# Half of a depthwise convolution's taps move from VectorE to GpSimd in a two-block transformer kernel

## The chip, the cores and the metric

One core of a Trainium2 chip runs the whole program. TensorE (PE) multiplies, its weights are loaded beside it (PEld). VectorE (DVE) and ScalarE (ACT) work element by element and read the accumulator memory, PSUM; GpSimd (POOL) works on SBUF only; SyncE (SP) issues the DMAs. The metric is the device time of one execution in microseconds. A measurement of this kernel tells a change of about 0.3% (7 us) from none.

## What is computed

Two blocks of two layers each, 256 tokens x and 256 context tokens, 1024 wide. Layers 1 and 2 are attention, pooling and Fourier mixing with a gated feed-forward part. Layers 3 and 4 are the second block; the part that the change touches is its convolution branch:

```
def conformer_conv(u, w_dw, b_dw, ln_g, ln_b):
    a, g = u[..., :CONV_WIDTH], u[..., CONV_WIDTH:]      # 512 channels each
    z = a * jax.nn.sigmoid(g)
    pad = CONV_K // 2                                     # CONV_K = 31
    z = lax.conv_general_dilated(z, w_dw[:, None, :].astype(z.dtype), window_strides=(1,),
                                 padding=[(pad, pad)], dimension_numbers=('NWC', 'WIO', 'NWC'),
                                 feature_group_count=CONV_WIDTH) + b_dw
    return jax.nn.silu(layernorm(z, ln_g, ln_b))

def merge_branches(...):
    y_conv = conformer_conv(...) @ w_conv_out
    y_attn = attn @ w_attn_out
    g = jax.nn.sigmoid(gate_logits + b_gate)
    return (g_conv * y_conv + g_attn * y_attn) @ w_out
```

Beside it stands attention with 8 heads, each the difference of two softmax maps. Layer 3 does this for x and for the context (512 columns), layer 4 for x alone (256 columns of queries and convolution, 512 of keys).

## The kernel before

All activations lie with channels on the 128 partitions and tokens along the columns. Every weight block of 8 x 128 x 128 is streamed from memory by SP into one of four buffers (raw); ACT copies it to w_hi in a rounded format (L1582), DVE subtracts to get the rest w_lo (L1852, the "split"), and PE does three products for each 128 x 128 tile: w_lo with the high part of the activations, w_hi with the low and with the high part (L1443 to L1445). ACT and DVE run three blocks ahead of PE. A plan written out in Python (plan()) puts steps in one list; each engine walks that list and emits its share, so the order of steps is the order in every engine's queue, and semaphores hold the engines together.

In layers 3 and 4 the attention runs head by head. While PE does the blocks for the next head's q, k and v, DVE and ACT do the current head's softmax: DVE takes maxima (L2123, L2127), ACT the exponentials (L1745), DVE joins the two maps (e_t, L2148), PE transposes them (L1525) and multiplies with v (L1543). DVE also rotates q and k (L2022 to L2041, L2089, L2090), scales k (L2096) and scales the heads' outputs (L2163 to L2179).

The convolution is spread between these. The 512 channels are four tiles. Tile t's gate and value blocks are multiplied to the padded input z_pad (L1978, the "gated product"); tiles 0 and 1 come ahead of head 0, tile 2 in head 0 and tile 3 in head 1. From there each tap is one DVE instruction into z_sum: the first a product plus the bias (L2190, TENSOR_SCALAR), the other 30 a product added to the sum (L2193, SCALAR_TENSOR_TENSOR). z_pad and z_sum are parts of the tile stage. The plan's conv_taps(count) always takes the tile with the fewest taps done, and taps_due() spreads what is left evenly over the slots up to the end of head 6. There conv_add (step lna, L2199 to L2201) adds the four tiles for the layer norm; its mean, variance and scaling follow in head 7, beside eight gate blocks. The gates' sigmoids (ACT, L1651) go to gate_t and to buffers of q, k and v that are free by then.

```
                        if j == 0:
                            wait(dve, s.glu[t])
                            nc.vector.tensor_scalar(dst, src, w, col(s.layer, "b_dw", t), ALU.mult, ALU.add).then_inc(S["tap_done"], 1)
                        else:
                            dve.wait_ge(S["tap_done"], before)
                            nc.vector.scalar_tensor_tensor(out=dst, in0=src, scalar=w, in1=dst, op0=ALU.mult, op1=ALU.add)\
                                .then_inc(S["tap_done"], 1)
```

POOL does only the pooling windows of layers 1 and 2 (L1817 to L1828), at 57 to 79 and 644 to 658 us.

Of the kernel before, what the change touches and what calls it, by code (L numbers as in the profile page):

```python
# [22 lines left out]
ALU = mybir.AluOpType  # L23
# [5 lines left out]
NX = 256  # L29
# [14 lines left out]
ADA_BANKS = 3  # L44
LAYERS = 4
UNITS_IN = (1, 2, 2, 2, 2, 2)
LAM_INIT = [0.8 - 0.6 * float(np.exp(-0.3 * i)) for i in range(2)]


# [50 lines left out]
def plan():  # L100
# [36 lines left out]
    def after(name):  # L137
        return name, c.get(name, 0)
# [653 lines left out]
    def layer_second(layer, seam, ada_head=()):  # L792
# [8 lines left out]
        def conv_taps(count):  # L801

            todo = []
            for _ in range(count):
                left = [t for t in range(len(glu)) if glu[t].role == "glu" and taps_done[t] < CONV_K]
                if not left:
                    break
                t = min(left, key=lambda t: (taps_done[t], t))
                before_it = tap_value[t]
                tap_value[t] = signal("tap_done")[1]  # L810
                todo.append((t, taps_done[t], before_it))
                taps_done[t] += 1
            if todo:
                step("tap", todo=todo, n=n, layer=layer, glu=[g.rel for g in glu])

        def taps_due(slots, per_head):

            left = 4 * CONV_K - sum(taps_done)
            return left if slots == 1 else max(0, -(-(left - 2 * 3 * slots // per_head) // slots))

        def conv_gate(t):
# [4 lines left out]
        def conv_value(t):  # L826
            g = glu[t]
            glu[t] = w("w_ca", t, n, "glu", other=g, free=last.get(("cz", 0)))
            last["sgl", g.qg] = glu[t].rel

        def conv_pair(t):
            conv_gate(t)
# [5 lines left out]
        def conv_add():  # L838
            s = step("lna", n=n, layer=layer)
            s.taps = after("tap_done")  # L840
            state["sum"] = signal("ln_sum")

        def conv_mean():
# [100 lines left out]
        def conv_gate_of(m):  # L944
            def go():
                s = w("w_gt", m, n, "sig", tile=m)
                s.qg, s.qg_free = take("gate", 4, None)
                if m in (1, 2, 3):
                    s.qg_free = last[("qT", "kT", "v")[m - 1], 0]
                s.qg += 2  # L950
                conv_gates.append(s)
            return go
# [175 lines left out]
def build(nc, xin, ctx2, vec, cvec, lamv, wsmall, const, stream, out):  # L1128
# [5 lines left out]
    with ExitStack() as ctx:  # L1134
# [106 lines left out]
        def col(layer, name, j=0, n=1):  # L1241
# [2 lines left out]

        names = """wb_done part_done out_act out_dve hi_ready lo_ready ada_used mods_read mods_ready square_done square_added
            aux_ready aux_read guess_ready rstd_done xn_ready xc_ready xh_ready act_ready qk_ready windows_done pt_ready pt_read
            scores_done max_ready score_exp p_ready pv_done mix_ready lin_hi hid_hi relu_done half_out tap_done o_ready
            o_mean o_guess ox_ready ox_hi ln_sum ln_sq ln_x ln_h s_done ln_done vec_in cond_in lam_in const_in ctx2_in small_in stored part_mods
            silu_ready turn_ready turn_read dve_seq act_seq pool_seq bank_zero lam_ready sum_exp q_guess q_norm conv_ready""".split()
        S = {n: ctx.enter_context(nc.semaphore(n)) for n in names}  # L1250
# [548 lines left out]
        @block.gpsimd  # L1799
        def _(pool):  # L1800
            chain = [0]

            def link(ins):
                chain[0] += 1
                ins.then_inc(S["pool_seq"], 1)
                pool.wait_ge(S["pool_seq"], chain[0])

            for s in steps:
                if s.kind != "windows":
                    continue  # L1810
                ns = s.n // NX
                pool.wait_ge(S["const_in"], 32)
                wait(pool, s.ready)
                for i in range(2):
                    u = p_in[:, i, 0:ns, :]
                    a, b = p_sum[0][:, 0:ns, :], p_sum[1][:, 0:ns, :]
                    link(nc.gpsimd.tensor_tensor(a[:, :, 1:prow], u[:, :, 0:prow - 1], u[:, :, 1:prow], ALU.add))  # L1817
                    link(nc.gpsimd.tensor_tensor(b[:, :, 2:prow - 1], a[:, :, 1:prow - 2], a[:, :, 3:prow], ALU.add))
                    top, bottom = a, b
                    if i == 1:  # L1820
                        link(nc.gpsimd.tensor_tensor(a[:, :, 4:prow - 3], b[:, :, 2:prow - 5], b[:, :, 6:prow - 1], ALU.add))
                        link(nc.gpsimd.tensor_tensor(b[:, :, 8:prow - 7], a[:, :, 4:prow - 11], a[:, :, 12:prow - 3], ALU.add))
                    for g, t in enumerate((top, bottom)):
                        rows = slice(HD * g, HD * g + HD)
                        for h in range(ns):
                            dst = p_out[rows, i, h * NX:(h + 1) * NX]
                            link(nc.gpsimd.tensor_tensor(dst, t[rows, h, PPAD:PPAD + NX], inv[rows, i, :], ALU.mult))
                            ins = nc.gpsimd.tensor_tensor(dst, dst, u[rows, h, PPAD:PPAD + NX], ALU.subtract)  # L1828
                            if (i, g, h) == (1, 1, ns - 1):
                                ins.then_inc(S["windows_done"], 1)  # L1830
                            else:
                                link(ins)
# [3 lines left out]
        def _(dve):  # L1836
# [48 lines left out]
            for s in steps:  # L1885
# [296 lines left out]
                elif s.kind == "tap":  # L2182
                    for t, j, before in s.todo:
                        n = s.n // NX
                        src = z_pad[:, t, 0:n, j:j + NX]
                        dst = z_sum[:, t, 0:s.n].rearrange("p (s n) -> p s n", n=NX)
                        w = col(s.layer, "w_dw", t * CONV_K + j)
# [7 lines that stand above are left out]
                elif s.kind == "lna":  # L2195
                    z = [z_sum[:, t, 0:s.n] for t in range(4)]
                    a = z_sq[:, 0, 0:s.n]
                    dve.wait_ge(S["tap_done"], s.taps[1])
                    link(nc.vector.tensor_tensor(a, z[0], z[1], ALU.add))  # L2199
                    link(nc.vector.tensor_tensor(a, a, z[2], ALU.add))  # L2200
                    nc.vector.tensor_tensor(a, a, z[3], ALU.add).then_inc(S["ln_sum"], 1)  # L2201
                elif s.kind == "lnc":
                    dve.wait_ge(S["aux_ready"], s.made.aux_value)
                    for t in range(4):
                        z = z_sum[:, t, 0:s.n]
                        ins = nc.vector.scalar_tensor_tensor(out=z, in0=aux[:, 0:s.n], scalar=-1.0 / 512, in1=z,
                                                             op0=ALU.mult, op1=ALU.add)
                    ins.then_inc(S["aux_read"], 1)
                elif s.kind == "lnv":
                    a = z_sq[:, 0, 0:s.n]  # L2210
                    for t in range(1, 4):
                        dve.wait_ge(S["ln_sq"], s.made.sqs[1] - 3 + t)
                        ins = nc.vector.tensor_tensor(a, a, z_sq[:, t, 0:s.n], ALU.add)
                        if t < 3:
                            link(ins)
                    ins.then_inc(S["ln_sum"], 1)
                elif s.kind == "lnx":
                    wait(dve, s.norm_done)

                    def zn(t):  # L2220
                        nc.vector.tensor_tensor(z_sq[:, t, 0:s.n], z_sum[:, t, 0:s.n], aux[:, 0:s.n], ALU.mult).then_inc(S["ln_x"], 1)

                    def zlo(t):
                        dve.wait_ge(S["ln_h"], s.h0 + t + 1)
                        nc.vector.tensor_tensor(conv_lo[:, t, 0:s.n], z_sq[:, t, 0:s.n],
                                                conv_hi[:, t, 0:s.n].bitcast(F32), ALU.subtract).then_inc(S["conv_ready"], 1)

                    zn(0)
                    for t in range(1, 4):
                        zn(t)  # L2230
                        zlo(t - 1)
                    zlo(3)
                elif s.kind == "merge":
                    wait(dve, s.xh)
                    nc.vector.tensor_tensor(act_lo[:, s.m, 0:s.n], merged[:, s.m, 0:s.n], act_hi[:, s.m, 0:s.n].bitcast(F32),
                                            ALU.subtract).then_inc(S["act_ready"], 1)
# [158 lines left out]
```

## Time and profile before

| what | value |
|---|---|
| runs, median (lowest to highest) | 2384.16 us (2380.02 to 2387.83) |
| profiled execution, span of its instructions | 2381.0 us |
| PE busy | 2312.4 us, 97% |
| DVE busy | 1349.6 us, 57% |
| ACT busy | 1077.6 us, 45% |
| POOL busy | 33.5 us, 1% |
| mean granted TensorE clock | 0.992 |

For the profiled execution the span is the time that is known; the runs' median is 3.2 us above it. Busy shares are means over stages with different limits: the convolution is in layers 3 and 4, at about 989 to 1271 and 1886 to 2062 us, and how full each engine is there is read from windows of those stretches. A busy PE is not PE at its peak, since matmuls are pipelined and their ends modelled.

### The profile page before, as it was taken

The numbers are of one execution on the slowest core, as the hardware profiler recorded it, in microseconds if no ns is written. First come the engines' busy times: TensorE is split into PE (matmuls) and PEld (weight loads), VectorE is DVE, ScalarE is ACT, GpSimd is POOL, SyncE is SP. The second block draws the span as 40 slices with busy tenths as digits, with TensorE's granted clock in tenths as the row PEclk, the third lists the DMA queues.
The fourth block names the chain that finished last, engine by engine and source line by source line (L and its number), as shares of the span: only waits on it lengthen the run. The fifth ranks groups of instructions, "written<-read, shape, count | busy, mean of one in ns | idle before, by whom it ended". The sixth has DMA issues, their size and how long they took to land.

```text
span 2381.0 us, 36140 instructions
## 1 busy us (share of the span) xinstructions
PE 2312.4 (97%) x14230; PEld 1894.7 (80%) x14230; DVE 1349.6 (57%) x2393; ACT 1077.6 (45%) x2066; POOL 33.5 (1%) x40
## 2 busy tenths in 40 slices
PE   8999999999889999999999999999999999999999
PEld 6658878778857999777667788888888887798888
DVE  5454432333646767577886434534434778756776
ACT  4343422223545555545556423522323765655543
POOL 0300000000100000000000000000000000000000
PEclk9999999999999999999999999999999999999999
DMA  8473333333365555255554322222222222154554
GB/s 312 169 272 110 98 115 124 115 126 105 107 230 178 195 177 179 92 197 191 196 207 151 106 97 84 85 98 98 97 95 92 89 89 72 58 164 151 188 184 151
DMA packets 95319, 335.97 MB, mean 141 GB/s; under 512 B 10672, under 2 KB 12720, under 8 KB 95024
## 3 DMA queue, kind: packets, MB, share of 16 engines
q1 hardware_dynamic: 95152, 333.67, 41.3%
q8 instruction: 114, 1.87, 0.3%
q14 instruction: 53, 0.43, 0.1%
HBM read 332.58 MB, written 1.05 MB: 140 GB/s over the span
## 4 chain that ended last, share of the span: by engine, by line
PE 85%; DVE 6%; ACT 5%; issue 2%; DMA 2%; SPq 0%; ACTq 0%; DVEq 0%
PE out L1443 19%; PE out L1444 19%; PE out L1445 19%; PE out L1437 7%; PE out L1441 3%; PE sc L1516 2%; DVE w_lo L1852 2%; DMA raw<-stream 2%; PE pt L1525 1%; PE out L1381 1%; PE pv L1543 1%; ACT w_hi L1582 1%; PE pv L1541 1%; PE pt L1381 1%; PE aux L1341 1%
## 5 line engine op out<-in xcount | busy, mean ns | idle before, releaser
L1443 PE MATMUL out<-act,w_lo 128*128 128x512 f32 (+1 forms) x1816 | 650.3, 358 | 8.8 <-DVE w_lo L1852 3.1
L1582 ACT CAST w_hi<-raw 128x1024 fp32r<-128x1024 f32 (+2 forms) x444 | 453.0, 1023 | 411.5 <-PE out L1445 337.5
L1444 PE MATMUL out<-act,w_hi 128*128 128x512 f32 (+1 forms) x1816 | 637.5, 351 | 0.0
L1445 PE MATMUL out<-act,w_hi 128*128 128x512 f32 (+1 forms) x1816 | 637.1, 351 | 0.0
L1852 DVE TENSOR_TENSOR w_lo<-raw,w_hi 128x1024 fp32r<-128x1024 f32 (+2 forms) x444 | 528.4, 1193 | 126.6 <-ACT w_hi L1582 126.4
L1443 PEld LDWEIGHTS out<-act,w_lo 128*128 128x128 f32 x1816 | 345.5, 190 | 65.3 <-issue 13.3
L1445 PEld LDWEIGHTS out<-act,w_hi 128*128 128x128 f32 x1816 | 345.3, 190 | 45.5
L1444 PEld LDWEIGHTS out<-act,w_hi 128*128 128x128 f32 x1816 | 345.7, 190 | 43.5
L1443 PE MATMUL out<-mix,w_lo 128*128 128x512 f32 (+1 forms) x734 | 261.2, 356 | 1.0 <-DVE mix L2157 1.0
L1444 PE MATMUL out<-mix,w_hi 128*128 128x512 f32 (+1 forms) x734 | 260.1, 354 | 0.0
L1445 PE MATMUL out<-mix,w_hi 128*128 128x512 f32 (+1 forms) x734 | 260.0, 354 | 0.0
L1987 DVE SCALAR_TENSOR_TENSOR x<-out,mods,x 128x256 f32<-128x256 f32 x214 | 98.0, 481 | 250.0 <-PE out L1445 215.5
L1437 PE MATMUL out<-mix,w_hi 128*128 128x512 f32 x452 | 156.1, 397 | 0.9 <-issue 0.9
L1443 PEld LDWEIGHTS out<-mix,w_lo 128*128 128x128 f32 x734 | 138.6, 189 | 22.6 <-issue 2.2
L1445 PEld LDWEIGHTS out<-mix,w_hi 128*128 128x128 f32 x734 | 138.7, 189 | 19.4
L1444 PEld LDWEIGHTS out<-mix,w_hi 128*128 128x128 f32 x734 | 138.7, 189 | 19.3
L2193 DVE SCALAR_TENSOR_TENSOR stage<-stage,vecs 128x512 f32<-128x512 f32 (+1 forms) x240 | 137.5, 613 | 1.7
L1745 ACT ACTIVATE e_t<-sc,smax,rq 128x512 f32<-128x512 f32 (+1 forms) x144 | 100.7, 708 | 55.7 <-DVE smax L2127 55.6
L1961 DVE TENSOR_TENSOR e_t<-e_t,out 128x512 f32<-128x512 f32 (+1 forms) x34 | 20.2, 593 | 176.8 <-PE out L1445 174.5
L1437 PE MATMUL out<-act,w_hi 128*128 128x512 f32 x328 | 115.0, 399 | 2.5 <-DVE w_lo L1852 1.5
L1441 PE MATMUL out<-mix,w_lo 128*128 128x256 f32 x394 | 110.5, 280 | 0.0
L1437 PEld LDWEIGHTS out<-mix,w_hi 128*128 128x128 f32 x452 | 81.5, 188 | 16.6 <-issue 1.4
(281 smaller groups left out, 2883.2 us busy)
## 6 DMA issues: line engine op xcount, KB each, us to landing
raw<-stream SPq DMA_DIRECT2D x604, 512.0 KB, 3.5
raw<-stream SPq DMA_DIRECT2D x16, 384.0 KB, 3.1
raw<-stream SPq DMA_DIRECT2D x16, 256.0 KB, 2.7
x<-xin SPq DMA_DIRECT2D x4, 512.0 KB, 5.7
consts<-const SPq DMA_DIRECT2D x1, 1344.0 KB, 8.2
x<-ctx SPq DMA_DIRECT2D x1, 1024.0 KB, 5.9
out<-x SPq DMA_DIRECT2D x8, 128.0 KB, 1.7
consts<-const SPq DMA_DIRECT2D x1, 320.0 KB, 5.6
```

Source lines behind the costliest of these rows:

```text
L1381: ins = nc.tensor.matmul(ada_bank[32 * q:32 * q + 2, s.half * NX:(s.half + 1) * NX], cv[:, s.layer // 2, s.k, :], u[:, q], start=(s.k == 0 ...
L1437: ins = nc.tensor.matmul(two, wh, both, start=(k == 0), stop=end)
L1441: nc.tensor.matmul(ps, wl, xh, start=False, stop=False)
L1443: nc.tensor.matmul(ps, wl, xh, start=(k == 0), stop=False)
L1444: nc.tensor.matmul(ps, wh, xl, start=False, stop=False)
L1445: ins = nc.tensor.matmul(ps, wh, xh, start=False, stop=(k == s.nk - 1))
L1516: ins = nc.tensor.matmul(scb[h][:, t * n:(t + 1) * n], q_t[rows, it.qslot, queries], k_t[rows, it.kslot, a:b], start=True, stop=True)
L1582: nc.scalar.copy(w_hi[:, number % HL, 0:n], raw[:, place[number] % RAW, 0:n]).then_inc(S["hi_ready"], 1)
L1745: ins = nc.scalar.activation(e_t[:, 2 * it.e + h, cols], scb[h][:, cols], ACT.Exp, scale=rq[:, it.qslot, j:j + 1], bias=smax[:, it.e, at:a ...
L1852: nc.vector.tensor_tensor(w_lo[:, number % HL, 0:n], raw[:, place[number] % RAW, 0:n], w_hi[:, number % HL, 0:n].bitcast(F32), ALU.subtrac ...
L1987: ins = nc.vector.scalar_tensor_tensor(out=x[:, s.m, cols], in0=ps[:, at:at + wide], scalar=mods[:, s.layer, s.gate + s.m, h:h + 1], in1=x ...
L2193: nc.vector.scalar_tensor_tensor(out=dst, in0=src, scalar=w, in1=dst, op0=ALU.mult, op1=ALU.add)\
```

## The change

Tiles 1 and 3 of the convolution leave DVE. As soon as the tile's gated product is done, POOL does all 31 taps of it in one run: the first tap as before, and for each other tap a product into gate_t (TENSOR_SCALAR) and a sum into z_sum (TENSOR_TENSOR), each waiting for the one before. DVE keeps tiles 0 and 2, spread over the same slots. The add of the four tiles waits for both engines, and the first gate's sigmoid, which writes gate_t, waits for that add.

```
+POOL_TILES = (1, 3)
...
-                left = [t for t in range(len(glu)) if glu[t].role == "glu" and taps_done[t] < CONV_K]
+                left = [t for t in range(len(glu)) if glu[t].role == "glu" and t not in POOL_TILES and taps_done[t] < CONV_K]
...
+        def pool_taps(t):
+
+            s = step("ptap", j=t, n=n, layer=layer, glu=glu[t].rel)
+            s.made = signal("pool_product", CONV_K - 1)[1] - CONV_K + 1
+            s.done = signal("pool_tap", CONV_K)[1] - CONV_K
+
...
-            left = 4 * CONV_K - sum(taps_done)
+            left = (4 - len(POOL_TILES)) * CONV_K - sum(taps_done)
...
             last["sgl", g.qg] = glu[t].rel
+            if t in POOL_TILES:
+                pool_taps(t)
...
             s.taps = after("tap_done")
+            s.pool_taps = after("pool_tap")
...
                 s.qg, s.qg_free = take("gate", 4, None)
+                if m == 0:
+                    s.qg_free = state["sum"]
...
             for s in steps:
+                if s.kind == "ptap":
+                    ns = s.n // NX
+                    t = s.j
+                    total = z_sum[:, t, 0:s.n].rearrange("p (s n) -> p s n", n=NX)
+                    product = gate_t[:, 0:s.n].rearrange("p (s n) -> p s n", n=NX)
+                    wait(pool, s.glu)
+                    nc.gpsimd.tensor_scalar(total, z_pad[:, t, 0:ns, 0:NX], col(s.layer, "w_dw", t * CONV_K),
+                                            col(s.layer, "b_dw", t), ALU.mult, ALU.add).then_inc(S["pool_tap"], 1)
+                    for j in range(1, CONV_K):
+                        pool.wait_ge(S["pool_tap"], s.done + j)
+                        nc.gpsimd.tensor_scalar(product, z_pad[:, t, 0:ns, j:j + NX], col(s.layer, "w_dw", t * CONV_K + j),
+                                                None, ALU.mult).then_inc(S["pool_product"], 1)
+                        pool.wait_ge(S["pool_product"], s.made + j)
+                        nc.gpsimd.tensor_tensor(total, total, product, ALU.add).then_inc(S["pool_tap"], 1)
+                    continue
...
                     dve.wait_ge(S["tap_done"], s.taps[1])
+                    dve.wait_ge(S["pool_tap"], s.pool_taps[1])
```

The order of instructions on DVE in one head of layer 4, before: from the rotation of q (turn, q_t) over taps (stage<-stage,vecs) and the maxima (smax) to the means of the head before (o_ms).

```order
L2030 TENSOR_TENSOR turn<-consts,pt 128x256
L2193 SCALAR_TENSOR_TENSOR stage<-stage,vecs 128x256 x3
L2035 TENSOR_TENSOR q_t<-q_t,turn 128x256
L2039 SCALAR_TENSOR_TENSOR q_sq<-q_ms,q_sq 128x4
L2041 SCALAR_TENSOR_TENSOR rq<-q_sq,q_y 128x4
L2193 SCALAR_TENSOR_TENSOR stage<-stage,vecs 128x256 x3
L2123 TENSOR_REDUCE smax<-sc 128x2
L2127 SCALAR_TENSOR_TENSOR smax<-smax,rq 128x2
L2163 SCALAR_TENSOR_TENSOR o_ms<-ssum 128x2
L2164 SCALAR_TENSOR_TENSOR o_ms<-o_ss,o_ms 128x2
```

The same place with the change, whose lines lie 27 further down:

```order
L2057 TENSOR_TENSOR turn<-consts,pt 128x256
L2220 SCALAR_TENSOR_TENSOR stage<-stage,vecs 128x256 x3
L2062 TENSOR_TENSOR q_t<-q_t,turn 128x256
L2066 SCALAR_TENSOR_TENSOR q_sq<-q_ms,q_sq 128x4
L2068 SCALAR_TENSOR_TENSOR rq<-q_sq,q_y 128x4
L2220 SCALAR_TENSOR_TENSOR stage<-stage,vecs 128x256
L2150 TENSOR_REDUCE smax<-sc 128x2
L2154 SCALAR_TENSOR_TENSOR smax<-smax,rq 128x2
L2190 SCALAR_TENSOR_TENSOR o_ms<-ssum 128x2
L2191 SCALAR_TENSOR_TENSOR o_ms<-o_ss,o_ms 128x2
```

The second group has one tap in place of three; nothing else moved, and the fixed group of three in the rotation stayed.

DVE at the add of the four tiles in layer 3, before, with the semaphores that each instruction waits for (mix is the head's output, stage the convolution, smax and w_lo what comes next for PE):

```order
L2179 SCALAR_TENSOR_TENSOR mix<-aux,vecs,mix 128x512 [waits ox_hi]
L2199 TENSOR_TENSOR stage<-stage 128x512 [waits tap_done]
L2200 TENSOR_TENSOR stage<-stage 128x512 [waits dve_seq]
L2201 TENSOR_TENSOR stage<-stage 128x512 [waits dve_seq]
L2123 TENSOR_REDUCE smax<-sc 128x2 [waits scores_done]
L2127 SCALAR_TENSOR_TENSOR smax<-smax,rq 128x2 [waits q_norm,dve_seq]
L1852 TENSOR_TENSOR w_lo<-raw,w_hi 128x1024 [waits hi_ready]
```

And with the change:

```order
L2206 SCALAR_TENSOR_TENSOR mix<-aux,vecs,mix 128x512 [waits ox_hi]
L2227 TENSOR_TENSOR stage<-stage 128x512 [waits pool_tap,tap_done]
L2228 TENSOR_TENSOR stage<-stage 128x512 [waits dve_seq]
L2229 TENSOR_TENSOR stage<-stage 128x512 [waits dve_seq]
L2150 TENSOR_REDUCE smax<-sc 128x2 [waits scores_done]
L2154 SCALAR_TENSOR_TENSOR smax<-smax,rq 128x2 [waits q_norm,dve_seq]
L1879 TENSOR_TENSOR w_lo<-raw,w_hi 128x1024 [waits hi_ready]
```

The order is the same; the first add waits for POOL's taps as well.

POOL, where its program ended before (the pooling windows of layer 2), with the change; the last two rows then go on in turn:

```order
L1854 TENSOR_TENSOR stage<-stage,consts 64x256 [waits pool_seq]
L1855 TENSOR_TENSOR stage<-stage 64x256 [waits pool_seq]
L1827 TENSOR_SCALAR stage<-stage,vecs 128x512 [waits out_dve]
L1831 TENSOR_SCALAR gate_t<-stage,vecs 128x512 [waits pool_tap]
L1834 TENSOR_TENSOR stage<-stage,gate_t 128x512 [waits pool_product]
```

Behind the windows POOL now has two runs of 61 instructions in each of layers 3 and 4.

## Rows read from the trace of the kernel before

**Rows 1.** Windows: us, then busy us (count) of PE, PEld, DVE, ACT, POOL, clock, DMA.

```profile
1001.00:1094.00 93.00, 90.23 (x592) 66.02 (x588) 62.90 (x113) 44.18 (x104) 0.00 (x0) 0.98 0.49 167
1143.00:1177.60 34.60, 34.15 (x255) 23.83 (x253) 28.03 (x55) 18.53 (x52) 0.00 (x0) 1.00 0.59 217
1974.50:1998.50 24.00, 23.19 (x144) 18.48 (x143) 19.99 (x49) 13.34 (x37) 0.00 (x0) 1.00 0.20 67
```

**Rows 2.** Waits of PE at 990 to 1270 us: total us, times, longest.

```profile
PE pt L1525 <- DVE e_t L2148: 3.8, 3, 2.8
```

**Rows 3.** The same at 1890 to 2063 us.

```profile
PE pt L1525 <- DVE e_t L2148: 2.8, 4, 0.8
```

**Rows 4.** Groups of DVE by shape: busy us, mean ns, idle before.

```profile
L1852 DVE TENSOR_TENSOR w_lo<-raw,w_hi 128x1024 fp32r<-128x1024 f32 x412 | 502.5, 1222 | 116.7 <-ACT w_hi L1582 116.5
...
L2193 DVE SCALAR_TENSOR_TENSOR stage<-stage,vecs 128x512 f32<-128x512 f32 x120 | 85.2, 746 | 0.8
...
L2193 DVE SCALAR_TENSOR_TENSOR stage<-stage,vecs 128x256 f32<-128x256 f32 x120 | 52.3, 479 | 0.9
...
L2190 DVE TENSOR_SCALAR stage<-stage,vecs 128x512 f32<-128x512 f32 x4 | 2.2, 546 | 0.1
...
L2190 DVE TENSOR_SCALAR stage<-stage,vecs 128x256 f32<-128x256 f32 x4 | 1.6, 412 | 0.1
```

**Rows 5.** Groups of POOL by shape.

```profile
L1817 POOL TENSOR_TENSOR stage<-stage 128x271 f32<-128x271 f32 x2 | 1.4, 688 | 564.9 <-ACT stage L1640 564.9
...
L1821 POOL TENSOR_TENSOR stage<-stage 128x530 f32<-128x530 f32 x1 | 1.1, 1074 | 0.1
```

**Rows 6.** Timeline of POOL from 57 us: start, us, engine, line, operation.

```profile
60.55 0.75 POOL L1828 TENSOR_TENSOR stage<-stage 64x256 f32<-64x256 f32 x1
61.37 1.61 POOL L1827 TENSOR_TENSOR stage<-stage,consts 64x256 f32<-64x256 f32 x1
...
64.68 0.73 POOL L1828 TENSOR_TENSOR stage<-stage 64x256 f32<-64x256 f32 x1
...
66.30 1.66 POOL L1828 TENSOR_TENSOR stage<-stage 64x256 f32<-64x256 f32 x1
```

**Rows 7.** Timeline of DVE in the same time.

```profile
60.53 0.17 DVE L2050 SCALAR_TENSOR_TENSOR n_r<-n_sq,n_y 128x8 f32<-128x8 f32 x1
60.61 1.77 DVE L1852 TENSOR_TENSOR w_lo<-raw,w_hi 128x1024 fp32r<-128x1024 f32 x1
64.79 0.69 DVE L2096 TENSOR_TENSOR k_t<-qg,aux 128x512 f32<-128x512 f32 x1 [2.41 <-PE aux L1341]
...
67.28 0.97 DVE L2028 TENSOR_TENSOR q_t<-qg,consts 128x256 f32<-128x256 f32 x1
```

**Rows 8.** Timeline of DVE, the first instruction of two heads of layer 4.

```profile
1974.56 0.42 DVE L2028 TENSOR_TENSOR q_t<-qg,consts 128x256 f32<-128x256 f32 x1
...
1998.59 0.42 DVE L2028 TENSOR_TENSOR q_t<-qg,consts 128x256 f32<-128x256 f32 x1
```

**Rows 9.** Timeline of DVE and ACT: tiles 1 and 3, the adds, the first gate.

```profile
1000.50 0.69 DVE L1978 TENSOR_TENSOR stage<-e_t,out 128x512 f32<-128x512 f32 x1 [2.63 <-PE out L1445]
...
1093.29 0.69 DVE L1978 TENSOR_TENSOR stage<-e_t,out 128x512 f32<-128x512 f32 x1 [1.37 <-PE out L1445]
...
1885.81 0.42 DVE L1978 TENSOR_TENSOR stage<-e_t,out 128x256 f32<-128x256 f32 x1 [1.61 <-PE out L1445]
...
2062.43 0.41 DVE L2199 TENSOR_TENSOR stage<-stage 128x256 f32<-128x256 f32 x1
...
2069.10 0.47 ACT L1651 ACTIVATE gate_t<-out,vecs 128x256 f32<-128x256 f32 x1
```

**Rows 10.** Windows of 4 us around a long wait of PE, columns as in rows 1.

```profile
1008.00:1012.00 4.00, 1.59 (x16) 0.33 (x8) 3.29 (x6) 1.84 (x4) 0.00 (x0) 1.00 0.27 78
1012.00:1016.00 4.00, 3.64 (x18) 3.23 (x19) 3.97 (x8) 1.53 (x4) 0.00 (x0) 0.75 0.97 385
1016.00:1020.00 4.00, 4.00 (x16) 3.15 (x15) 3.42 (x7) 2.36 (x7) 0.00 (x0) 0.83 0.16 61
```

More of the change, by code:

```diff
@@ L1246, in build @@
             aux_ready aux_read guess_ready rstd_done xn_ready xc_ready xh_ready act_ready qk_ready windows_done pt_ready pt_read
-            scores_done max_ready score_exp p_ready pv_done mix_ready lin_hi hid_hi relu_done half_out tap_done o_ready
+            scores_done max_ready score_exp p_ready pv_done mix_ready lin_hi hid_hi relu_done half_out tap_done pool_tap pool_product o_ready
             o_mean o_guess ox_ready ox_hi ln_sum ln_sq ln_x ln_h s_done ln_done vec_in cond_in lam_in const_in ctx2_in small_in stored part_mods
```

## The prediction

> **What bounds the kernel now.** I read the windows of the stretches first, then the waits of PE, then the groups of DVE and POOL, then the two engines' timelines side by side. In the stretches where the convolution runs, PE is busy 90.2 of 93.0 us, 34.2 of 34.6 and 23.2 of 24.0 [rows 1]: TensorE sets the time. VectorE is next: 62.9 of 93.0, 28.0 of 34.6 and 20.0 of 24.0 us in the same rows, so it idles 30.1, 6.6 and 4.0 us. What PE waits for from DVE is little: the transposes of the probabilities wait for the normalisation (e_t L2148) 3.8 us in layer 3 and 2.8 us in layer 4 [rows 2, 3]. POOL has no instruction there (0.00 in all of these rows). So a shorter DVE has at most those 6.6 us of waits to give back, while a longer DVE soon becomes the bound: its slack is 6.6 us in a head of layer 3 and 4.0 us in one of layer 4.
>
> **What leaves DVE.** Of 4 x 31 taps a layer, 62 go. A DVE tap costs 746 ns at 512 columns and 479 ns at 256 [rows 4]; three in a row go at about 0.70 and 0.42 us each, as they overlap, and I use these. By the order of the instructions about 13 taps leave the first stretch (9.2 us), 6 a head after that (4.2 us; 18 become 12) and 8 a head in layer 4 (3.4 us; 18 become 10). None lies on PE's path unless DVE is late.
>
> **What POOL does.** 61 instructions a tile: 31 TENSOR_SCALAR and 30 TENSOR_TENSOR, each waiting for the one before, so 122 a layer. A TENSOR_TENSOR took 1.07 us at 530 columns and 0.69 at 271 [rows 5]; I use 1.07 and 0.70. A TENSOR_SCALAR on POOL is in no row. From above: no cheaper than a TENSOR_TENSOR, 1.07 and 0.70. From below: on DVE the TENSOR_SCALAR tap takes 546 and 412 ns where the two-tensor tap takes 746 and 479 [rows 4], 0.73 and 0.86 of it; the same ratio on POOL gives 0.78 and 0.60. Nothing excludes 1.5 times the upper value, 1.60 and 1.05, so I keep that for the range. I take the middle, 0.93 and 0.65; a mean POOL instruction is then 1.00 us in layer 3 and 0.675 in layer 4. Tile 1 is ready when its gated product ends, at 1001 and 1886 us; tile 3 of layer 3 at 1094; the sum that needs them runs at 2062 in layer 4 [rows 9].
>
> **The price: two engines that take turns.** The trace shows POOL beside DVE around 57 to 68 us. A 64x256 POOL instruction takes 0.73 us alone and 1.61 and 1.66 when a DVE w_lo split runs [rows 6]. The w_lo split took 1.77 us instead of 1.22, and the product of q with the rope table (L2028) 0.97 instead of 0.42 [rows 4, 7, 8]: each 0.55 longer, which is the POOL instruction less 0.2. Both read two tensors from SBUF. The k_t product (L2096), which reads one from PSUM, kept its 0.69 beside a running POOL instruction, which kept its 0.73 [rows 6, 7]. So the two never run together where DVE reads two SBUF tensors; L2028 had been issued right behind the split and still let POOL's waiting instruction pass first. A POOL that always has its next instruction ready therefore puts one of its own between two such DVE instructions, and each turn costs DVE a POOL instruction less 0.2: 0.80 us in layer 3, 0.475 in layer 4. Only very short ones (0.17 us) pass in pairs, as at 60.53 [rows 7].
>
> **The sum.** Turns are counted from the DVE timeline: every instruction with two SBUF inputs, the short ones at half, less those that follow a PSUM read.
> 1. Layer 3, tile 1 (1001 to 1094). 52 such instructions without taps, 25 of them short, and 20 taps: 55 turns. 55 x 0.80 = 44.0, less 9.2 for the taps that left, less 30.1 idle: +4.7.
> 2. Layer 3, tile 3. A head has 12 long and 14 short ones and 12 taps: 30 turns. 30 x 0.80 = 24.0, less 4.2, less 6.6 idle: +13.2 on 34.6 us. Beside these 30 POOL gets about 5 more through while DVE reads PSUM, so 61 instructions last 1.75 heads: +23.1.
> 3. Layer 4. A head has 10 long and 12 short ones and 10 taps: 26 turns. 26 x 0.475 = 12.4, less 3.4, less 4.0: +5.0 on 24.0 us [rows 1, 8]. With some 6 more beside them, 122 instructions last 3.8 heads: +19.0.
> 4. PE now waits some microseconds in one piece. After such a wait at 1009.6 (PE busy 1.59 of 4 us) the granted clock is 0.75 and 0.83 in the next two stretches of 4 us [rows 10], that is, part of the time at 1.2 instead of 2.4 GHz: 1.0 + 0.7 = 1.7 us lost. Once in each of 5.5 lengthened heads: +9.4. This could also be nothing.
> 5. When POOL is done, the later heads have fewer DVE taps and PE's short waits go: of 6.6 us, about half lies there: -3.
> Sum: 4.7 + 23.1 + 19.0 + 9.4 - 3 = +53 us, on a profiled span of 2381.0. The median of the runs, 2384.2, lies 3.2 above that span; I take the same around the new one: **2437 us**.
> With TENSOR_SCALAR at 0.78 and 0.60 the turns cost 0.725 and 0.45: 0.6 + 19.2 + 16.3 + 9.4 - 3 = +42. At 1.60 and 1.05 they cost 1.135 and 0.675: 23 + 41 + 39 + 9.4 - 3 = +109, that is 2493.
>
> **Costed at nothing.** The adds of the four tiles (L2199) now also wait for POOL; behind them in DVE's queue stand the next head's maxima (L2123) and splits, and PE waits for both. In layer 4 POOL has from 1886 to 2062 for 122 instructions, 1.44 us each [rows 9]. A turn of DVE lasts 0.45 there: 20.0 us busy in a head, less 3.4 for taps and 4.8 that read PSUM or one tensor, over 26. With its own 0.675 POOL needs 1.13, so it is done first. The first gate's sigmoid (ACT, gate_t L1651) now waits for those adds, because POOL's products live in gate_t; at 2069.10 it comes some 5 us behind their end [rows 9]. If the adds were late, it and ACT's splits and copies behind it would be late with them. SP's queue does not move.
>
> **Rivals.**
> - *A cheap product, 2417 us.* The two POOL rows lie on a line of 0.29 us and 1.47 ns a column [rows 5]. If half of the slope is the second tensor, a TENSOR_SCALAR costs 0.67 and 0.48, a turn 0.67 and 0.39, and the sum is 0 + 16.3 + 10.4 + 9.4 - 3 = +33. 15%. The Trainium skill (GPSIMD Engine Reference, Engine selection) calls one-input GpSimd instructions roughly line-rate and sends two-input ones to VectorE; 512 columns at its 1.2 GHz and the 0.29 would be 0.72 us, an estimate from that page, and the sum +35. No row here shows it.
> - *Turns at the full price, 2478 us.* If the 0.2 us that overlapped for 64 rows do not overlap for 128, a turn costs 1.00 and 0.675: 15.7 + 33.6 + 38.6 + 9.4 - 3 = +94. Against it: two rows with 0.55 of 0.73. 10%. The Trainium skill (SBUF — State Buffer, Who interferes with whom) has it so: a DVE instruction with two SBUF inputs contends with a GpSimd instruction that reads SBUF, and the second fully blocks until the first finishes. The rows here show 0.2 less.
> - *DVE keeps its turn.* If POOL's waiting instruction lost against DVE's next one in half of the cases, the turns would cost 22, 12 and 6 us against 39.3, 10.8 and 7.4 us of slack and freed taps: +2 or less, 2384. For it: POOL rows at 0.73, undisturbed. Against it: L2028, which stood next and still waited. 9%.
> - *POOL comes last, 2410 us.* If POOL always lost, it would have only DVE's other time: 24.0 less 11.8 in a head of layer 4, 12.2 us for 16 instructions with their gaps of 0.08; 122 need 7.6 heads, and there are some 7.3. In layer 3 it is 17.2 us for 16, and 7.6 heads where 7 are. DVE would stand at the adds, about 20 and 8 us. 5%.
> - *Faster, 2376 us.* The two do not disturb each other in these shapes (128 rows, shifted columns), DVE gets 43 and 26 us shorter, and PE's 6.6 us of waits and a loss of clock of 1.7 go. It decides if the split stays at 1.22 us beside POOL. Against it stand 1.77 and 0.97. 5%.
> - *A dear product, 2538 us.* At twice the TENSOR_TENSOR, 2.14 and 1.40, a turn costs 1.40 and 0.85: 38 + 55 + 56 + 9.4 - 3 = +155. For it: no row has that instruction. 6%.
>
> **How the numbers follow.** The forecast, with the instruction between 0.78 and 1.60 us, has the rest, 50%. A measurement of this kernel tells about 0.3% from no change, 7 us. Faster by more: 0.05. Within: 0.09, DVE keeping its turn. Slower: 0.86. The range goes from 2398, between that rival and POOL coming last, to 2492, the upper bound of the unknown instruction; it leaves out 5 + 9 + 6 = 20%.
>
> **What would show it.** The w_lo splits in layers 3 and 4 beside POOL at 1.7 to 2.0 us instead of 1.22, and short DVE instructions at 0.5 to 0.9; POOL instructions of about 1.0 and 0.7 us, stretched to more while DVE runs; PE waiting for e_t L2148 some 5 us a head or more until POOL is done, then hardly at all; the stretch from the first tap to L2199 longer by some 25 to 30 us in layer 3 and by 20 in layer 4; the rest of the program unchanged. Wrong if splits keep 1.22, if the adds (L2199) wait for POOL, or if POOL's TENSOR_SCALAR is far from 0.93 and 0.65.

## The result, and the profile after

The changed kernel takes 2404.4 us in the median against 2385.8 for the kernel before on the same chip, a ratio of 1.0074 (95% interval 1.0051 to 1.0096): slower by some 18 us. One of the four executions took 2567.9 us at a mean granted clock of 0.846 and is not in the ratio; the median of the other three is 2402.2. The forecast was +53, so the sign and the range held and the size did not. The profiled execution took 2406.7 us (span 2404.9 against 2381.0). All lines of the code have moved: PE's and ACT's by 12, DVE's by 27 or 28 (the split L1852 is now L1879, the tap L2193 is L2220, the normalisation L2148 is L2175, the adds L2199 are L2227).

I cut the span at the gated products and the adds of the two layers, so that the same work lies between the cuts. First come three windows of the kernel before (layer 3 up to tile 3's gated product, layer 3 from there to the adds, layer 4 from its first gated product to its adds), columns as in [rows 1]:

```profile
986.59:1093.29 106.70, 103.94 (x656) 77.08 (x660) 69.93 (x124) 49.27 (x113) 0.00 (x0) 0.98 0.46 159
1093.29:1270.77 177.48, 175.03 (x1282) 122.33 (x1276) 140.70 (x275) 93.60 (x261) 0.00 (x0) 1.00 0.57 203
1877.74:2062.43 184.69, 181.60 (x1153) 147.57 (x1153) 150.42 (x344) 107.61 (x272) 0.00 (x0) 1.00 0.23 77
```

The same three windows of the changed kernel:

```profile
991.87:1107.00 115.13, 107.45 (x656) 78.83 (x659) 82.35 (x114) 49.34 (x113) 95.25 (x58) 0.96 0.43 148
1107.00:1294.29 187.29, 179.34 (x1282) 125.62 (x1276) 131.41 (x223) 93.90 (x261) 101.41 (x65) 0.97 0.54 192
1899.61:2086.87 187.26, 181.52 (x1152) 147.36 (x1151) 147.55 (x282) 108.07 (x272) 122.90 (x122) 1.00 0.23 76
```

The stretches grew by 8.4, 9.8 and 2.6 us. The rest of the 23.9 us of span lies outside them: 5.3 us more ahead of layer 3's first gated product, where the change does nothing yet, and 2.2 less between the layers and at the end. Window less PE's busy time gives what PE idles: it grew by 4.9, 5.5 and 2.7 us. PE's own busy time for the same matmuls grew by 3.5, 4.3 and -0.1 us: in layer 3 more of them ran at the lower clock. And DVE's busy time hardly changed: 213.8 us in layer 3 (the first two rows together) against 210.6, 147.6 in layer 4 against 150.4. So something ate up what the 62 taps a layer had cost DVE; the experiments below show that it is POOL's company.

What DVE's instructions cost now, layer 3 (groups by shape: busy us, mean ns of one, idle before):

```profile
L2220 DVE SCALAR_TENSOR_TENSOR stage<-stage,vecs 128x512 f32<-128x512 f32 x60 | 62.2, 1063 | 0.6
L1879 DVE TENSOR_TENSOR w_lo<-raw,w_hi 128x1024 fp32r<-128x1024 f32 x27 | 34.4, 1274 | 31.8 <-ACT w_hi L1594 31.8
...
L2062 DVE TENSOR_TENSOR q_t<-q_t,turn 128x256 f32<-128x256 f32 x7 | 6.2, 885 | 0.0
L2123 DVE TENSOR_TENSOR k_t<-qg,aux 128x512 f32<-128x512 f32 x8 | 5.5, 688 | 8.4 <-PE aux L1353 8.3
```

Against [rows 4] the tap went from 746 to 1063 ns, but the split only from 1222 to 1274. The k_t product, which reads PSUM, kept its 0.69 us. POOL's groups over the whole run:

```profile
L1831 POOL TENSOR_SCALAR gate_t<-stage,vecs 128x512 f32<-128x512 f32 x60 | 106.1, 1768 | 5.9
L1834 POOL TENSOR_TENSOR stage<-stage,gate_t 128x512 f32<-128x512 f32 x60 | 88.6, 1477 | 5.0
L1831 POOL TENSOR_SCALAR gate_t<-stage,vecs 128x256 f32<-128x256 f32 x60 | 68.7, 1145 | 5.9
L1834 POOL TENSOR_TENSOR stage<-stage,gate_t 128x256 f32<-128x256 f32 x60 | 52.9, 882 | 5.0
```

Both are dearer than I took them for. The shortest durations in POOL's timeline, which I take as undisturbed, are 1.56 us for a product at 512 columns (0.93 at 256) and 1.27 for a sum (0.73).

The clue stands in the two timelines side by side. POOL, from 1125 us, sums (L1834) and products (L1831) in turn:

```profile
1125.43 1.38 POOL L1834 TENSOR_TENSOR stage<-stage,gate_t 128x512 f32<-128x512 f32 x1
1126.91 1.62 POOL L1831 TENSOR_SCALAR gate_t<-stage,vecs 128x512 f32<-128x512 f32 x1
1128.62 1.31 POOL L1834 TENSOR_TENSOR stage<-stage,gate_t 128x512 f32<-128x512 f32 x1
1130.03 2.07 POOL L1831 TENSOR_SCALAR gate_t<-stage,vecs 128x512 f32<-128x512 f32 x1
```

DVE in the same time:

```profile
1125.59 1.50 DVE L2062 TENSOR_TENSOR q_t<-q_t,turn 128x256 f32<-128x256 f32 x1
...
1127.60 1.21 DVE L1879 TENSOR_TENSOR w_lo<-raw,w_hi 128x1024 fp32r<-128x1024 f32 x1
...
1128.92 1.03 DVE L2172 SCALAR_TENSOR_TENSOR srec<-srec,lam_minus,ssum 128x1 f32<-128x1 f32 x1
1129.98 0.77 DVE L2175 SCALAR_TENSOR_TENSOR e_t<-e_t,srec 128x512 f32<-128x512 f32 x1
...
1131.35 0.74 DVE L2220 SCALAR_TENSOR_TENSOR stage<-stage,vecs 128x512 f32<-128x512 f32 x1
```

The rope product (0.42 us before) and the tiny L2172 (0.22 before) started inside a sum, and both ended just behind it, 1.1 and 0.8 us late. The split ran its 1.21 us mostly inside a product, the tap wholly so and e_t all but its first 0.05 us, and all three kept about the time they have alone. Both kinds of POOL instruction read SBUF; in these rows only the one with two tensors held DVE.

The rest of the trace says nearly the same. I set each DVE instruction that reads two tensors from SBUF against the median of the same instruction in the kernel before. In layer 3 the 43 that started inside a sum took 0.75 us longer in the mean; the 108 that started inside a product took 0.11 longer (half of them nothing, the worst 0.45), and 143 that met neither took 0.00. In layer 4 it is 0.40 (40 instructions) and 0.05 (94).

What PE waits for in layer 3 after tile 3's gated product is not e_t any more (waits: us in all, times, longest):

```profile
PE pt L1393 <- DMA raw<-stream: 7.3, 3, 3.3
PE aux L1353 <- DVE n_r L2077: 0.4, 1, 0.4
PE pt L1537 <- DVE e_t L2175: 0.2, 1, 0.2
```

Before tile 3 it is e_t once (4.0 us) and a transpose on DVE once (2.0); in layer 4 it is the norm of k (L2077), 4.6 us in five pieces. The 4.0 us are the wait of 2.8 in [rows 2], lengthened: just ahead of e_t a tap took 1.75 us and L2172 0.46, together 1.2 more than alone. The 3.3 us can be followed too. ACT had the split's operand ready at 1125.4, DVE came to the split at 1127.60 behind the held instructions, and SyncE, which waits for that split before it refills the weight buffer, issued late. The window shows PE's idle time and then its clock:

```profile
1124.00:1128.00 4.00, 4.00 (x33) 2.68 (x32) 3.96 (x6) 2.49 (x6) 3.82 (x3) 1.00 0.06 24
1128.00:1132.00 4.00, 0.96 (x12) 0.33 (x11) 3.89 (x7) 0.47 (x3) 3.82 (x3) 0.96 0.52 175
1132.00:1136.00 4.00, 3.70 (x20) 2.02 (x21) 0.70 (x2) 0.67 (x4) 3.73 (x4) 0.50 1.01 387
1136.00:1140.00 4.00, 4.00 (x15) 3.56 (x14) 2.21 (x5) 3.21 (x12) 3.72 (x4) 0.50 0.25 97
1140.00:1144.00 4.00, 4.00 (x15) 3.23 (x14) 3.96 (x4) 1.24 (x3) 3.82 (x3) 0.76 0.00 0
```

PE is busy 0.96 of 4 us, and for the next 8 us the granted clock is 0.50, that is 1.2 of 2.4 GHz, then 0.76: 2.0 + 2.0 + 1.0 = 5 us of work lost behind one wait, three times the 1.7 that [rows 10] gave. Layer 3 has two more such falls, behind the 4.0 us wait for e_t and the 2.0 us wait for the transpose:

```profile
1019.00:1026.00 7.00, 6.59 (x22) 5.75 (x23) 5.50 (x8) 3.88 (x10) 6.64 (x5) 0.51 0.57 231
1080.00:1084.00 4.00, 3.62 (x24) 1.40 (x25) 3.38 (x9) 0.98 (x6) 3.82 (x3) 0.57 1.02 410
```

They cost 3.4 and 1.7 us, so the three come to some 10 us against the one fall of 1.7 before. Layer 4, whose waits are 1.3 us at most, has none between its cuts.

### The profile page after: what moved, and what is told of

The parts are those of the page before. It is cut to its first block, busy times and chain, and to the rows that moved or that the text cites. A ratio compares the mean times of both kernels' runs of the same rounds, so it can differ in the third digit from the quotient of the medians.

```text
span 2404.9 us, 36263 instructions
## 1 busy us (share of the span) xinstructions
PE 2321.9 (97%) x14230; PEld 1899.5 (79%) x14230; DVE 1349.8 (56%) x2269; ACT 1078.5 (45%) x2066; POOL 353.0 (15%) x284
## 4 chain that ended last, share of the span: by engine, by line
PE 81%; DVE 9%; ACT 4%; DMA 3%; issue 2%; SPq 0%; ACTq 0%; DVEq 0%
PE out L1455 19%; PE out L1456 18%; PE out L1457 18%; PE out L1449 7%; PE out L1453 3%; DMA raw<-stream 3%; PE sc L1528 2%; DVE w_lo L1879 2%; DVE stage L2220 2%; PE out L1393 1%; PE pt L1537 1%; PE pv L1553 1%; PE pv L1555 1%; PE pt L1393 1%; PE aux L1353 1%
## 5 line engine op out<-in xcount | busy, mean ns | idle before, releaser
L1879 DVE TENSOR_TENSOR w_lo<-raw,w_hi 128x1024 fp32r<-128x1024 f32 (+2 forms) x444 | 532.7, 1203 | 120.6 <-ACT w_hi L1594 120.4
L1831 POOL TENSOR_SCALAR gate_t<-stage,vecs 128x512 f32<-128x512 f32 (+1 forms) x120 | 174.8, 1457 | 11.8
L1456 PEld LDWEIGHTS out<-mix,w_hi 128*128 128x128 f32 x734 | 138.7, 189 | 19.3
L1457 PEld LDWEIGHTS out<-mix,w_hi 128*128 128x128 f32 x734 | 138.7, 189 | 19.3
L1834 POOL TENSOR_TENSOR stage<-stage,gate_t 128x512 f32<-128x512 f32 (+1 forms) x120 | 141.6, 1180 | 10.0
```

The source lines that it names most:

```text
L1456: nc.tensor.matmul(ps, wh, xl, start=False, stop=False)
L1457: ins = nc.tensor.matmul(ps, wh, xh, start=False, stop=(k == s.nk - 1))
L1831: nc.gpsimd.tensor_scalar(product, z_pad[:, t, 0:ns, j:j + NX], col(s.layer, "w_dw", t * CONV_K + j), None, ALU.mult).then_inc(S["pool_pro ...
L1834: nc.gpsimd.tensor_tensor(total, total, product, ALU.add).then_inc(S["pool_tap"], 1)
L1879: nc.vector.tensor_tensor(w_lo[:, number % HL, 0:n], raw[:, place[number] % RAW, 0:n], w_hi[:, number % HL, 0:n].bitcast(F32), ALU.subtrac ...
```

## The experiments

Two theories on the hold: **S**, only POOL's two-input sums hold DVE's two-input instructions; **E**, each POOL instruction does, as the prediction counted its turns. **O** is the doubt whether POOL's company is the cause at all. Ratios are to the kernel before on the same chip, with 95% intervals; stretches and DVE's busy time are from the profiled runs, between the same cuts. The kernels "no POOL taps", "products twice" and "sums twice" leave out part of the convolution's work; the others leave out nothing.

| kernel | us | ratio | layer 3 | layer 4 | DVE busy, 3 | 4 |
|---|---|---|---|---|---|---|
| before | 2383 to 2386 | 1 | 284.2 | 184.7 | 210.6 | 150.4 |
| changed | 2404.4 | 1.0074 (1.0051-1.0096) | 302.4 | 187.3 | 213.8 | 147.6 |
| no POOL taps | 2376.3 | 0.9974 (0.9961-0.9986) | 280.6 | 181.0 | 171.5 | 126.7 |
| products twice | 2381.1 | 0.9988 (0.9979-0.9997) | 285.0 | 181.5 | 189.8 | 134.3 |
| sums twice | 2458.6 | 1.0310 (1.0293-1.0326) | 342.1 | 204.4 | 253.8 | 162.5 |
| two-operation product | 2413.9 | 1.0128 (1.0114-1.0142) | 310.7 | 190.7 | 218.6 | 147.9 |
| sums apart | 2409.8 | 1.0097 (1.0080-1.0115) | 304.8 | 188.5 | 225.0 | 153.0 |
| own taps late | 2401.0 | 1.0072 (1.0059-1.0084) | 298.7 | 187.3 | 202.0 | 147.6 |
| layer 4 only | 2386.4 | 1.0014 (1.0005-1.0023) | 285.0 | 187.2 | 210.7 | 147.6 |
| tile 1 only | 2392.7 | 1.0037 (1.0024-1.0050) | 292.7 | 186.1 | 214.5 | 150.1 |
| tile 3 only | 2398.3 | 1.0063 (1.0049-1.0077) | 295.5 | 187.1 | 217.7 | 150.2 |

**No POOL taps.** The loop over taps 1 to 30 is cut:

```diff
-                    for j in range(1, CONV_K):
-                        ...
```

> Left out: taps 1 to 30 of the channel tiles 1 and 3, on both engines; each tile keeps its first product on POOL, and everything else of the changed kernel stays, its order and its waits. Theory S (only POOL's two-input sums hold DVE) and theory E (each POOL instruction holds DVE, as the prediction counted its turns) both say that POOL's company is the whole cost: without it DVE is shorter by 43 us in layer 3 and 26 us in layer 4, PE's waits for e_t (3.8 and 2.8 us before) go, and the time is 2374 to 2384 us; the stretch from the gated product to the adds of layer 3 is 284 us or less (284.2 before, 302.4 after). Theory O (the moved taps, waits and the late gate cost it, not POOL's company): 2395 to 2405 us, the stretch still about 300 us.

2376.3 us: O falls. Freed of the taps, the kernel is 7 us faster than before, with the order, the late gate and the new wait of the adds all in place; the changed kernel's loss, and 7 us more, is POOL's company. With this order of instructions the 7 us bound what moving these taps could bring.

**Products twice.**

```diff
-                        nc.gpsimd.tensor_tensor(total, total, product, ALU.add)
+                        nc.gpsimd.tensor_scalar(total, product, col(...), None, ALU.mult)
```

> Left out: the sums of tiles 1 and 3; each of POOL's two-input sums is replaced by a second TENSOR_SCALAR of the same shape, so POOL still has 122 instructions a layer and all of them have one tensor input. Theory S: nothing holds DVE for long any more; splits keep 1.2 to 1.3 us, taps at 512 columns 0.75 to 0.85 us (1.07 after), and the time is near that without POOL's taps, 2376 to 2390 us. Theory E: 122 turns at 1.57 less 0.2 us are dearer than after's mean of 1.57 and 1.28: 2405 to 2425 us, taps at 1.07 us or more. Theory O: 2400 to 2407 us.

2381.1 us, S's number and far from E's. POOL is as long at work as after (208 us in layer 3 against 197), and the groups of DVE between 1000 and 1320 us read:

```profile
L2220 DVE SCALAR_TENSOR_TENSOR stage<-stage,vecs 128x512 f32<-128x512 f32 x57 | 48.6, 881 | 0.5
L1879 DVE TENSOR_TENSOR w_lo<-raw,w_hi 128x1024 fp32r<-128x1024 f32 x29 | 36.1, 1244 | 43.3 <-ACT w_hi L1594 43.2
```

The tap's 881 ns lies a little above S's 750 to 850, so a product is not quite free: DVE's busy time is 18.3 us above that without POOL taps, 0.15 us for each of 120 products, and in the timeline a lone tap takes 0.74 or, at worst, 1.18.

**Sums twice.**

```diff
-                        nc.gpsimd.tensor_scalar(product, z_pad[...j:j + NX], col(...), None, ALU.mult)
+                        nc.gpsimd.tensor_tensor(product, z_pad[...j:j + NX], z_pad[...0:NX], ALU.add)
```

> Left out: the products of tiles 1 and 3; each is replaced by a two-input TENSOR_TENSOR of the same shape, so POOL has 122 instructions a layer and 120 of them have two tensor inputs. Theory S: the count of turns that the prediction made is now the true one, at 1.28 less 0.2 us in layer 3 and 0.73 less 0.2 in layer 4: 55 x 1.08 - 9.2 - 30.1 = 20, 1.75 x (30 x 1.08 - 4.2 - 6.6) = 38, 3.8 x (26 x 0.53 - 3.4 - 4.0) = 24 and 9 for the clock, some 90 us: 2475 us, from 2445 to 2490; taps at 512 columns 1.5 us or more. Theory E: as many turns as after, and POOL's instruction shorter (1.28 instead of 1.57): 2390 to 2406 us. Theory O: 2400 to 2407 us.

2458.6 us, inside S's range and 50 above E's. POOL's instructions are shorter than after, yet the loss is four times as large. The same two groups, from 1000 to 1320 us:

```profile
L2219 DVE SCALAR_TENSOR_TENSOR stage<-stage,vecs 128x512 f32<-128x512 f32 x58 | 68.9, 1216 | 0.5
L1878 DVE TENSOR_TENSOR w_lo<-raw,w_hi 128x1024 fp32r<-128x1024 f32 x24 | 41.2, 1720 | 27.2 <-ACT w_hi L1594 27.2
```

Here is the split of 1.7 us that I had forecast for the change. The tap's 1216 ns fall short of S's 1.5 us; the 38 taps that started while POOL was at work took 1.46 in the mean. DVE's busy time is 82.3 us above that without POOL taps, 0.69 for each of 120 sums.

**Two-operation product.** The first tap, with a product and a sum in one instruction, took 0.77 us in tile 3 of layer 3 (1.20 in tile 1) where the products took 1.56; so the products are written that way:

```diff
-                        nc.gpsimd.tensor_scalar(product, z_pad[...], col(...), None, ALU.mult)
+                        nc.gpsimd.tensor_scalar(product, z_pad[...], col(...), 0.0, ALU.mult, ALU.add)
```

> The product on POOL is written with two operations (times the weight, plus 0.0) as its first tap is (times the weight, plus the bias); nothing is left out. In the trace of after the first tap takes 0.77 and 0.56 us at 512 and 256 columns, the products 1.57 and 0.93. If it is the second operation that makes it shorter, the products take 0.77 and 0.56; if it is something else of the first tap (no shift of columns, its output), they stay at 1.57. With short products, theory S: the 60 sums a layer hold DVE as before in two thirds of the time: 2398 to 2412 us. Theory E: a turn falls from 1.23 us in the mean (1.57 and 1.28 less 0.2) to 0.83: 2384 to 2396 us. With long products: 2402 to 2407 us.

The product does get shorter, 0.69 us at the least and 0.96 in the mean:

```profile
L1834 POOL TENSOR_TENSOR stage<-stage,gate_t 128x512 f32<-128x512 f32 x60 | 87.4, 1456 | 5.0
L1831 POOL TENSOR_SCALAR gate_t<-stage,vecs 128x512 f32<-128x512 f32 x60 | 57.6, 961 | 5.9
```

And the kernel gets slower, 2413.9 us, just above S's range: a POOL with less to do hurts more. E had it the other way round. My reading is that its sums follow each other faster while it lasts. Layer 4 fits that, where DVE's busy time is as after (147.9 against 147.6) and the stretch 3.4 us longer; but it is not shown alone, as this form of product holds DVE longer too. In layer 3 the 54 DVE instructions that started inside one took 0.24 us longer in the mean, against 0.82 for the 38 that started inside a sum.

**Sums apart.** If dense sums hurt, sparse ones might not. A second product, written over at once, puts more time between two sums (in layer 3 they come 4.4 us apart where after has 3.4):

```diff
-                        nc.gpsimd.tensor_scalar(product, ..., None, ALU.mult)
+                        for i in range(2):
+                            nc.gpsimd.tensor_scalar(product, ..., *((0.0, ALU.mult, ALU.add), (None, ALU.mult))[i])
```

> Nothing is left out; a product that is written over at once is added ahead of each product (the two-operation form, 0.77 and 0.56 us at 512 and 256 columns), so POOL does the same 120 sums a run of two layers, but each 0.85 and 0.64 us later: some 117 us a tile instead of 92 in layer 3, 146 a layer instead of 122 in layer 4, still done before the adds. Theory S (only sums hold DVE): the same hold on more heads with their slack; the stretch of layer 3 falls from 302.4 to 292 to 299 us, layer 4 from 187.3 to 185 to 187, the time to 2392 to 2402. Theory E (each POOL instruction holds DVE): half as many turns again, so the heads beside POOL are as slow as after and there are more of them: 2408 to 2425 us.

2409.8 us: S's forecast of 2392 to 2402 missed, and by the two intervals the run can't be told from the changed kernel. DVE's busy time in layer 3 is 11.2 us above after's, 0.19 for each of the 60 products added. That agrees with the 0.15 above, and S as I had put it, with products at nothing, was too simple. The number lies in E's range, but E's price of a turn does not fit: 60 more turns of 0.77 less 0.2 us would have been 34 us of DVE. Sums spread over more heads were no cheaper: what I hoped from DVE's slack is not there, and the reading that dense sums hurt gets no support here.

**Own taps late.** DVE's busy time in layer 3 is that of before, and yet 18 us are lost. P says it is the heads beside POOL that lack slack, T that only the total counts. This kernel keeps DVE's own taps of layer 3 back until head 4:

```diff
+            if both and state.get("head", 0) < 4:
+                count = 0
...
+            state["head"] = h
```

> Nothing is left out. In layer 3 DVE's own taps (tiles 0 and 2) wait until head 4, by when POOL is nearly done; POOL's instructions and layer 4 stay as after. In after about 38 of DVE's 62 taps stand in the first four heads, at 1.07 us each beside POOL. Theory P (it is where the hold falls that counts: DVE's busy time in layer 3 is 213.8 us after and 210.6 before, but heads beside POOL lack slack and later heads have some 15 us of 35 idle): the first heads get some 40 us of DVE back, the stretch of layer 3 falls from 302.4 to 285 to 294 us, and the time to 2386 to 2397. Theory T (it is DVE's total that counts): the same 62 taps are only moved, 2400 to 2408 us.

2401.0 us and a stretch of 298.7: P missed. The time is in T's range and no different from the changed kernel's, but T's premise failed as well, since the total did not stay. DVE is 11.7 us less busy, as most of its taps no longer meet POOL, and the time does not show it. The heads that got the taps pay, most where POOL is still at work, as two windows of this kernel show:

```profile
1095.00:1130.00 35.00, 34.83 (x254) 24.12 (x253) 20.95 (x32) 18.60 (x49) 33.09 (x23) 1.00 0.56 197
1165.00:1200.00 35.00, 29.10 (x196) 19.58 (x192) 31.52 (x42) 13.20 (x37) 33.08 (x22) 0.90 0.54 188
```

With DVE at 21.0 of 35 us PE is nearly full beside a POOL that is busy 33.1; with DVE at 31.5 PE loses 5.9 us. I read this as place counting, with a shift that overfilled the next place. That is argued from these windows; whether an even spread would do better was not tried.

**Layer 4 only.** In layer 3 DVE keeps all four tiles:

```diff
+        pool_tiles = () if both else POOL_TILES
...
-            if t in POOL_TILES:
+            if t in pool_tiles:
```

> Nothing is left out. POOL takes tiles 1 and 3 in layer 4 only; in layer 3 DVE keeps all four tiles, as before. Theory S: layer 4's own stretch is 187.3 us against 184.7 before, so the time is 2382 to 2390 us, within what can be told from before. The prediction's step for layer 4 (+19.0): 2400 us or more.

2386.4 us, +3 where the prediction's step had +19, and in S's range.

**One tile only.** `POOL_TILES = (1,)`, then `(3,)`, in both layers:

> Nothing is left out. POOL takes tile 1 alone in both layers, DVE the other three. In after, the stretch of layer 3 is 8.4 us longer than before up to tile 3's gated product, while POOL does tile 1, and 9.8 us longer behind it, while it does tile 3. Theory A (each tile's sums cost by themselves): layer 3 at 290 to 295 us instead of 284.2, layer 4 at 185 to 187 instead of 184.7, the time 2389 to 2397. Theory C (DVE's slack takes in half the hold, and only the second tile goes beyond it): layer 3 at 284 to 287, the time 2381 to 2388.

> Nothing is left out. POOL takes tile 3 alone in both layers, DVE the other three. Theory A: the 9.8 us of the second part of layer 3 stay, layer 3 at 291 to 297 us, layer 4 at 185 to 187, the time 2390 to 2399. Theory C: 2381 to 2388 us, layer 3 at 284 to 287. The prediction's step for tile 3 alone (13.2 us a head for 1.75 heads, +23.1, and 9.5 in layer 4): 2410 or more.

2392.7 and 2398.3 us: A (each tile costs by itself), and not C (DVE's slack takes in half the hold). One tile costs 0.37% and 0.63%, both together 0.74%. That is less than their sum, but within what the intervals allow, so the times do not show that the second tile is cheaper. DVE's busy time in layer 3 does show it: 3.9 and 7.1 us above before for one tile, 3.2 for both, as with both DVE has fewer taps of its own. No version beat the kernel before with its work complete, and with a bound of 7 us no further one was tried.

## Why the prediction was right in sign and wrong in size

**What failed: "The price: two engines that take turns".** It says that a POOL with its next instruction ready puts one of its own between any two of DVE's two-input instructions. The rows it rests on, the POOL rows of 1.61 and 1.66 us and the splits of 1.77 beside them [rows 6, 7], are all TENSOR_TENSOR. I carried the price over to the product, of which no row existed, and only bounded its duration, never whether it holds DVE at all. With products twice in place of sums the hold all but goes (18.3 us of DVE in layer 3 where the change has 42.3); with sums twice it doubles (82.3).

The Trainium skill (SBUF — State Buffer, Who interferes with whom) says that a DVE instruction with two SBUF inputs contends with a GpSimd instruction that reads SBUF. The trace agrees for both kinds of POOL instruction, but who pays differs. Beside a sum it is DVE, to within the overlap of 0.2 us that the rows of before had; beside a product, which reads SBUF too, DVE pays 0.15 us, and the product itself goes from 1.56 to 1.77 in the mean. For the price the measurement decides.

**A second mistake hid the first.** My product (0.93, 0.65 us) and sum (1.07, 0.70) were too cheap; alone they are 1.56, 0.93 and 1.27, 0.73. With the real prices (a turn is their mean less 0.2: 1.22 and 0.63) my own count gives 28 + 45 + 34 + 9.4 - 3 = +113 us, 2497, outside the range. That the range held is therefore luck: two errors of opposite sign. With all-sum prices (1.08 and 0.53) it gives 20 + 38 + 24 + 9.4 - 3 = +88, and the kernel with sums twice measured +75 (its added sums are a little shorter, 1.04 and 0.61 us alone, which makes it +69). So the count of turns was nearly sound for a POOL whose every instruction holds DVE. The change is not such a POOL.

**The terms of the sum.** 1, layer 3 tile 1: +4.7 forecast, 4.9 more idle time of PE, but not for my reason. DVE got 12.4 us busier where I had 34.8. By my sum that would have vanished in DVE's idle time; yet the wait for e_t grew to 4.0 us while DVE idled 32.8 us elsewhere in the stretch. 2, tile 3: +23.1 against 5.5, though DVE got 9.3 us less busy there. So counting turns against DVE's slack is itself too coarse: a held instruction delays what stands behind it, whatever slack DVE has later. 3, layer 4: +19.0 against 2.7. These two carry the miss. 4, the clock: +9.4 against 7.8, near by luck: three falls of 3.4, 1.7 and 5.1 us, less the one before, instead of five and a half more of 1.7. 5, later heads: -3, while the kernel without POOL taps shows that the freed taps are worth 7.

**What was to be seen.** Splits of 1.7 to 2.0 us: no, 1.27 in the mean; of the 18 beside POOL 15 start under a product, and a sum that comes meanwhile waits for them (1.75 us in the mean). Short DVE instructions at 0.5 to 0.9: yes (rope 0.89, L2172 0.48). POOL at 1.0 and 0.7, stretched: stretched yes, the size no. PE waiting for e_t 5 us a head: no, 4.2 us in all of layer 3; most of the waiting moved to the weight stream. "SP's queue does not move", costed at nothing, was wrong: I had not followed the split through SyncE's queue. The stretches 25 to 30 and 20 us longer: no, 18.2 and 2.6. Of the three signs of being wrong two came: most splits kept 1.22, and the product is 1.56 and 0.93. The third did not, as the adds do not wait for POOL. POOL's last sums, and the first add of each layer:

```profile
1212.86 1.27 POOL L1834 TENSOR_TENSOR stage<-stage,gate_t 128x512 f32<-128x512 f32 x1
...
2041.26 0.76 POOL L1834 TENSOR_TENSOR stage<-stage,gate_t 128x256 f32<-128x256 f32 x1
```

```profile
1294.29 0.68 DVE L2227 TENSOR_TENSOR stage<-stage 128x512 f32<-128x512 f32 x1
...
2086.87 0.41 DVE L2227 TENSOR_TENSOR stage<-stage 128x256 f32<-128x256 f32 x1
```

**The rivals.** "Faster" fell with the changed kernel's ratio, and the 7 us of the run without POOL taps bound it. "A cheap product" had the number of the price wrong for the form in the change and right for the two-operation form (0.69 and 0.48 us alone, against its 0.67 and 0.48). The Trainium skill's line on one-input instructions (GPSIMD Engine Reference, Engine selection), from which that rival's sentence made 0.72 us, agrees with the two-operation form, not with the one-operation product at 1.56, which is slower than the two-input sum. "DVE keeps its turn" was nearest to layer 4's number, and wrong in its mechanism: there DVE still waits behind sums.

## What to carry to other kernels

Price a second engine's company by the kind of instruction it runs: a row that shows one kind holding its neighbour says nothing of the kind beside it. When work moves from DVE to POOL as two-input instructions on SBUF, count what these take from DVE beside what leaves it; here 60 sums and 60 products took back 42 us of DVE's time in layer 3 and 21 in layer 4, where the taps had cost it 39 and 24. And follow a late engine through every queue behind it: here the wait came out at the weight stream, by way of a buffer that was freed late.

## What the runs showed that I had not expected

- A one-operation TENSOR_SCALAR on POOL takes 1.56 us at 128x512, and 0.93 at 128x256; the same with a second operation (plus 0.0) takes 0.69 and 0.48.
- The hold goes both ways: with DVE alongside, a product of 1.56 us becomes 1.77 in the mean, and a sum of 1.27 becomes 1.48.
- What holds a DVE instruction for the 0.15 us, or at worst some 0.45, beside a product stays open. So does what it is in the sum that holds it, the second tensor or the operation; no run here separates them.
- A shorter POOL instruction made the kernel slower (2413.9 against 2404.4), at the same 60 sums a layer.
